# Reordering the delta-rule preparations and three weight-half edges in an eight-core encoder step

### Which function is being tuned?

```python
x = x + 0.5 * swiglu_ffn(x, ffn1...)            # first FFN
h = norm(x); proj = h @ w_in                    # q, k, v, gates of two mixers
# mixer A: band attention.  mixer B: gated delta rule, in blocks:
decay = exp(where(incl, gc[:, None] - gc[None, :], -inf))
kbeta = kc * bc[..., None]
a_mat = where(strict, (kbeta @ kc.T) * decay, 0) + eye
u, w  = triangular_solve(a_mat, [vc * bc, kbeta * exp(gc)])
kdec  = kc * exp(gc[-1:] - gc)[..., None]       # the "decayed keys"
s = s * glast + kdec.T @ v_n                    # scan over blocks
x = x + (sigmoid(gA) * (ya @ wa) + sigmoid(gB) * (ob @ wb)) @ w_mix_out
x = x + cross_attention(norm(x), mk, mv); mk, mv = norm(mem) @ wk, norm(mem) @ wv
y = norm(x + 0.5 * swiglu_ffn(x, ffn2...))
```

### What was edited?

In the delta rule the three gate products of a wave move behind its last group. The decayed keys kd are made by ScalarE in four per-tile activations after kbe, and `scaled` is signalled after kbe alone. The waits for the attention's end, the memory products and their stores move to the second group (VectorE keeps one wait for the attention's end before its first group's preparation).

```diff
-            for i, g in enumerate(groups):
+            for g in groups:
+                if g == GROUPS[1]:
+                    pe.wait_ge(k.ya_ready, 2)
+                    pe.wait_ge(k.mem_read, MEM_UNITS)
                 prepare(g)
-                if i >= len(groups) - EARLY_GATES:
-                    gate(gate_beside(w, i))
+            for i in range(EARLY_GATES):
+                gate(EARLY_GATES * w + i)
...
         def values(g):
             act.activation(vb, self.wide(self.bank("vt", g), n, P), ACT.Copy).then_inc(k.vb_made, 1)
+            act.wait_ge(k.scaled, group_no(g))
+            for j in range(4):
+                m = act.activation(kd[:, j, :], self.bank("kt", g)[0:n, j * P:(j + 1) * P], ACT.Copy, scale=k.dk[0:n, f0 + j:f0 + j + 1])
+            m.then_inc(k.vb_made, 1)
...
-            for dst, field in ((kbe, k.t2), (kd, k.dk)):
-                m = dve.tensor_tensor(dst, ...)
-            m.then_inc(k.scaled, 1)
+            dve.tensor_tensor(kbe, self.wide(self.bank("kt", g), n, P),
+                              k.t2[0:n, f0:f0 + 4]...).then_inc(k.scaled, 1)
...
+                if g == GROUPS[1]:
+                    memory_stored(k, dve)      # likewise on ScalarE
                 prepare(g)
```

```diff
+        upper_half(k, act, 9)
+        self.gate(act, 1, 3)
+        upper_half(k, act, 10)
+        self.upper(act, 1, 3)
         norm.upper(act, 0, T3)
         norm.upper(act, 0, T4)
-        upper_half(k, act, 9)
-        upper_half(k, act, 10)
-        self.gate(act, 1, 3)
-        self.upper(act, 1, 3)
...
                         for n in READY:
+                            if n == 0 and p == 2 * TURNS - 1:
+                                upper_half(k, act, down_half(TURNS - 1, 1, 1))
                             self.upper(act, p, n)
...
         for w in range(H_KV + 2, H_SHARED):
             upper_half(k, act, w)
-            if w == H_KV + 3:
-                k.norm2.square(act, 3)
+        k.norm2.upper(act, 1)        # stood ahead of these halves
+        k.norm2.square(act, 3)
```

More of the change, by code:

```diff
@@ L1056, in scalar @@
             for w in range(down_half(t, 0, 0) + LEAD - 1, down_half(t, 1, 1) + LEAD + 1):
-                if w < H_KV:
+                if w < H_KV - 1:
                     upper_half(k, act, w)
@@ L1066, in scalar @@
             k.norm2.root(act, n)
-        k.norm2.upper(act, 1)
     def add_u2(self, dve, p, z):
@@ L1158, in vector @@
         self.lower(dve, 1, 2)
-        norm.lower(dve, 0, T3)
-        norm.lower(dve, 0, T4)
         self.direct_hidden(dve, 1, 3)
@@ L1187, in vector @@
                     step(dve, m)
-                if t == 0 and i in (RING, 2 * RING):
-                    norm.lower(dve, 1, (T3, T4)[i // RING - 1])
+                if t == 0 and i % 4 == 3 and i < 16:
+                    norm.lower(dve, i // 8, (T3, T4)[i // 4 % 2])
                 dve.wait_ge(k.dense_done, down_job(t, i) + 1)
@@ L1295, in tensor @@
                 kv_product(u, n)
-                if (n, u) == (0, 1):
+                if (n, u) == (0, 2):
                     k.norm2.quarter_sums(pe, 3)
-                if (n, u) == (0, 2):
+                if (n, u) == (1, 0):
                     k.norm2.sums(pe, 3)
@@ L1401, in scalar @@
                 kv_evacuate(u, n)
-                if n == 0 and u == 1:
-                    k.norm2.fold(act, 3)
+                if n == 0 and u == 0:
                     k.norm2.upper(act, 2)
                 if n == 0 and u == 2:
+                    k.norm2.fold(act, 3)
+                if n == 1 and u == 0:
                     k.norm2.root(act, 3)
-            if n == 0:
+            if n == 1:
                 k.norm2.upper(act, 3)
@@ L1472, in vector @@
         k.norm2.wait(dve, k.n_split, 1)
+        k.norm2.scale(dve, 2)
         k.norm2.lower(dve, 1)
-        k.norm2.scale(dve, 2)
         k.norm2.lower(dve, 2)
@@ L1864, in slot_filler @@
     return "pa", slot - last - 1
-def gate_beside(w, i):
-    return EARLY_GATES * (w + 1) - len(WAVES[w]) + i
 def gate_place(i):
@@ L1880, in bank_jobs @@
     for w, groups in enumerate(WAVES):
-        for i, g in enumerate(groups):
+        for g in groups:
             jobs += [("gc", g), ("gram", g)] + [("qk", g)] * (g in OWN_GROUPS) + [("kt", g), ("vt", g)]
-            jobs += [("gate", gate_beside(w, i))] * (i >= len(groups) - EARLY_GATES)
+        jobs += [("gate", EARLY_GATES * w + i) for i in range(EARLY_GATES)]
         jobs += [("ys", g) for g in groups]
@@ L1946, in released @@
             eng.wait_ge(k.scaled, group_no(g))
+            if kind == "kt":
+                eng.wait_ge(k.vb_made, 2 * group_no(g))
         elif kind == "vt":
-            eng.wait_ge(k.vb_made, group_no(g))
+            eng.wait_ge(k.vb_made, 2 * group_no(g) - 1)
         elif kind == "ys":
@@ L2137, in tensor @@
         pe.wait_ge(k.l2_done, len(L2_ITEMS))
-        pe.wait_ge(k.ya_ready, 2)
-        pe.wait_ge(k.mem_read, MEM_UNITS)
         for w, groups in enumerate(WAVES):
-            for i, g in enumerate(groups):
+            for g in groups:
+                if g == GROUPS[1]:
+                    pe.wait_ge(k.ya_ready, 2)
+                    pe.wait_ge(k.mem_read, MEM_UNITS)
                 prepare(g)
-                if i >= len(groups) - EARLY_GATES:
-                    gate(gate_beside(w, i))
+            for i in range(EARLY_GATES):
+                gate(EARLY_GATES * w + i)
             for job in last_beside_ring(("ys", groups[0])):
@@ L2274, in values @@
         def values(g):
-            n, vb = size(g), self.buffers(g)[8]
+            n, kd, vb = size(g), self.buffers(g)[7], self.buffers(g)[8]
+            f0 = self.tiles(g)[0][2]
             act.wait_ge(k.kv_turned, group_no(g))
             act.activation(vb, self.wide(self.bank("vt", g), n, P), ACT.Copy).then_inc(k.vb_made, 1)
+            act.wait_ge(k.scaled, group_no(g))
+            for j in range(4):
+                m = act.activation(kd[:, j, :], self.bank("kt", g)[0:n, j * P:(j + 1) * P], ACT.Copy, scale=k.dk[0:n, f0 + j:f0 + j + 1])
+            m.then_inc(k.vb_made, 1)
         def pack(l, g, x):
@@ L2283, in scalar @@
         act.wait_ge(k.outs, 16 * 4)
-        memory_stored(k, act)
         def copy_own(w, slot):
@@ L2293, in scalar @@
             for i, g in enumerate(groups):
+                if g == GROUPS[1]:
+                    memory_stored(k, act)
                 prepare(g)
@@ L2296, in scalar @@
                     values(groups[i - 1])
-                if i >= len(groups) - EARLY_GATES:
-                    gate(gate_beside(w, i), ACT.Copy)
             values(groups[-1])
+            for i in range(EARLY_GATES * w, EARLY_GATES * (w + 1)):
+                gate(i, ACT.Copy)
             for g in groups:
@@ L2367, in prepare @@
             n, no = size(g), group_no(g)
-            nt, _, _, _, _, dt, kbe, kd, _ = self.buffers(g)
+            nt, _, _, _, _, dt, kbe, _, _ = self.buffers(g)
             f0 = self.tiles(g)[0][2]
@@ L2388, in prepare @@
             dve.wait_ge(k.kv_turned, no)
-            for dst, field in ((kbe, k.t2), (kd, k.dk)):
-                m = dve.tensor_tensor(dst, self.wide(self.bank("kt", g), n, P),
-                                      field[0:n, f0:f0 + 4].unsqueeze(2).to_broadcast([n, 4, P]), ALU.mult)
-            m.then_inc(k.scaled, 1)
+            dve.tensor_tensor(kbe, self.wide(self.bank("kt", g), n, P),
+                              k.t2[0:n, f0:f0 + 4].unsqueeze(2).to_broadcast([n, 4, P]), ALU.mult).then_inc(k.scaled, 1)
         def scan(w, slot):
@@ L2417, in vector @@
         dve.wait_ge(k.pre_act, 6)
-        dve.wait_ge(k.ya_ready, 2)
         dve.wait_ge(k.masks_loaded, 16 * MASK_LOADS)
         dve.wait_ge(k.outs, 16 * 4)
-        memory_stored(k, dve)
         for w, groups in enumerate(WAVES):
             arguments(groups[0])
+            if w == 0:
+                dve.wait_ge(k.ya_ready, 2)
             for i, g in enumerate(groups):
@@ L2426, in vector @@
                     arguments(groups[i + 1])
+                if g == GROUPS[1]:
+                    memory_stored(k, dve)
                 prepare(g)
```

### Where does the old version spend its time?

One profiled execution on the slowest core, in us unless ns is written; L12 is line 12 of the kernel. 1 busy time (PEld: TensorE's weight loads), 2 busy tenths in 40 slices (PEclk: granted clock), 3 DMA queues, 4 the chain that ended last, 5 costly groups with the idle time before them and its releaser, 6 DMA issues.

```text
span 1460.5 us, 27808 instructions; the slowest of 8 cores (1455.1 to 1460.5 us)
## 1 busy us (share of the span) xinstructions
PE 1427.5 (98%) x11373; PEld 1364.3 (93%) x11373; DVE 643.1 (44%) x1405; ACT 413.4 (28%) x879; POOL 499.7 (34%) x422
## 2 busy tenths in 40 slices
PE   8999999999999999999999999999989999999998
PEld 6999999999999999999989997968878899989998
DVE  4855453535545453554583923443175833220001
ACT  5533233132313313231351221353252421020001
POOL 1255546464554646455534663020041300000000
PEclk8999999999999999999999999899999989898899
DMA  6112121120312122021211114873210045847773
GB/s 190 44 30 73 38 59 37 51 74 23 73 37 59 33 56 71 25 73 37 73 30 37 51 60 138 251 224 125 91 45 30 23 145 165 282 149 239 240 246 123
DMA packets 56477, 140.58 MB, mean 96 GB/s; under 512 B 7120, under 2 KB 14608, under 8 KB 55328
## 3 DMA queue, kind: packets, MB, share of 16 engines
q1 hardware_dynamic: 49904, 122.58, 28.3%
q0 software_dynamic: 2368, 11.13, 2.6%
q10 hardware_dynamic: 4080, 5.08, 1.0%
HBM read 133.09 MB, written 5.67 MB: 95 GB/s over the span
## 4 chain that ended last, share of the span: by engine, by line
PE 92%; DVE 3%; issue 1%; ACT 1%; POOL 1%; DMA 0%; SPq 0%; DVEq 0%; ACTq 0%; POOLq 0%
PE psum L861 27%; PE psum L482 26%; PE psum L681 16%; PE psum L2852 3%; PE psum L1331 2%; PE psum L1228 2%; PE psum L2115 1%; PE psum L2122 1%; PE psum L2704 1%; PE psum L2096 1%; PE psum L881 1%; PE psum L1646 1%; PE psum L1670 1%; PE psum L2179 1%; PE psum L2183 1%
## 5 line engine op out<-in xcount | busy, mean ns | idle before, releaser
L610 POOL TENSOR_TENSOR w_lo<-w_raw,w_hi 128x512 fp32r<-128x512 f32 x204 | 276.6, 1366 | 355.3 <-ACT w_hi L580 348.8
L1192 DVE SCALAR_TENSOR_TENSOR x<-psum,x 128x260 f32<-128x260 f32 x352 | 145.7, 427 | 85.9 <-PE psum L482 85.9
L861 PE MATMUL psum<-bh,w_hi 128*128 128x260 f32 x1120 | 180.6, 283 | 0.0
L861 PE MATMUL psum<-bh,w_lo 128*128 128x260 f32 x1120 | 179.5, 282 | 0.0
L861 PE MATMUL psum<-bl,w_hi 128*128 128x260 f32 x1120 | 178.7, 281 | 0.0
L580 ACT ACTIVATE w_hi<-w_raw 128x512 fp32r<-128x512 f32 x176 | 105.4, 625 | 236.1 <-PE psum L482 162.3
L861 PEld LDWEIGHTS psum<-bh,w_hi 128*128 128x128 f32 x1120 | 153.4, 188 | 1.5
L861 PEld LDWEIGHTS psum<-bl,w_hi 128*128 128x128 f32 x1120 | 152.8, 189 | 0.0
L861 PEld LDWEIGHTS psum<-bh,w_lo 128*128 128x128 f32 x1120 | 152.7, 188 | 0.0
L482 PE MATMUL psum<-h_hi,w_hi 128*128 128x260 f32 x704 | 143.7, 285 | 6.2 <-POOL w_lo L610 6.2
L482 PE MATMUL psum<-h_hi,w_lo 128*128 128x260 f32 x704 | 142.0, 283 | 0.0
(11 more groups left out here) (412 smaller groups left out, 2311.9 us busy)
## 6 DMA issues: line engine op xcount, KB each, us to landing
plain<-plain_units SPq DMA_DIRECT2D x142, 512.0 KB, 4.7
w_raw<-units SPq DMA_DIRECT2D x164, 256.0 KB, 3.8
x<-xt SPq DMA_DIRECT2D x6, 520.0 KB, 11.2
ka_out<-ka ACTq DMA_DIRECT2D x1, 1312.0 KB, 4.7
bias<-bias_in POOLq DMA_DIRECT2D x2, 640.0 KB, 10.8
bias<-bias_in POOLq DMA_DIRECT2D x1, 1280.0 KB, 13.2
x<-xt SPq DMA_DIRECT2D x4, 260.0 KB, 4.6
mem<-memt POOLq DMA_DIRECT2D x1, 1024.0 KB, 9.8
```

Source lines behind the costliest of these rows:

```text
L610: pool.tensor_tensor(k.w_lo[PLACES[w]][:, :], half_fp32(k, w)[:, :], k.w_hi[PLACES[w]][:, :].bitcast(F32), ALU.subtract)\
L861: mm = pe.matmul(out, (k.w_lo if part == 2 else k.w_hi)[s][:, cols], (k.bl if part == 1 else k.bh)[z][j][:, c, :], start=(first and part = ...
L1192: dve.scalar_tensor_tensor(out=x, in0=k.ps[down_bank(t, i)][:, 0:BLK], scalar=0.5, in1=x, op0=ALU.mult, op1=ALU.add).then_inc(k.x_added, 1)
```

### What were the times without the change?

| what | value |
|---|---|
| median of 3 runs | 1477.14 us |
| profiled execution, its own time | 1462.32 us |
| its span (slowest core) | 1460.5 us; cores 1455.1 to 1460.5 |
| PE (TensorE matmul) busy | 1427.5 us, 98% |
| DVE (VectorE) / ACT (ScalarE) / POOL (GpSimd) busy | 643.1 / 413.4 / 499.7 us |
| chain that ended last | PE 92%, DVE 3%, ACT 1%, POOL 1% |
| 1050 to 1100 us, PE busy | 44.73 of 50 us |
| 1100 to 1150 us, PE busy | 45.84 of 50 us |
| 700 to 760 us, PE busy | 57.04 of 60 us |

### What was predicted before the run?

TensorE, busy for 98% of the span, was taken to bound the kernel. The delta preparations' 7.6 us and the edges' 4.0 us summed to 11.6 us less, so 1465.5 us, between 1461 and 1471.

### Faster or slower?

Faster: a run takes 0.73% less time than it did.

The kernel takes 1466.26 us after the change (median of 5 runs, 1463.59 to 1468.93) where it took 1477.14 us before (1474.73 to 1478.06). The ratio is 0.9927, with a 95% interval of 0.9912 to 0.9943: about 10.9 us less. The forecast was 11.6 us less.

A forecast was written before the change was run, and what follows sets the result against it.

The forecast's parts named there:

- TensorE bounds, so idle time won is time won: Whole kernel: TensorE is busy 98% of the span, so only its idle time can be won; 11.6 us in all.
- Gates behind cover the last latencies instead of standing between preparations: Delta preparations: gates run while the last group's nt and GpSimd's work finish, covering that latency; within the 7.6 us.
- VectorE paces these groups: Delta preparations: without kd, VectorE's work per group shrinks about 0.6 us, to near TensorE's 2.7 to 3.0 us.
- I leave about 2 us as waits ... and take 7.6 us: Delta preparations: of 9.6 us TensorE waits, about 2 us stay for nt and ScalarE's kd; 7.6 us gained.
- I take 1.5 and 2.5 us: Edges: waits for lower weight halves, 1.6 us at first turn's down products, 3.0 us before projections; 4.0 us gained.
- GpSimd ends ahead of the product: Edges: with upper halves made sooner, GpSimd finishes lower weight halves before TensorE's product; behind the 1.5 and 2.5 us.
- The moved lower parts fit between VectorE's additions: Lower parts of T3 and T4, moved, fit between VectorE's additions; no size of its own given.
- The rival, each group's chain laid open for 14 us: Delta preparations without gates between: some 2 us for each of seven groups, about 1480 us; chance of slower 0.05.

The follow-up runs named there:

- The Delta part alone: The kernel before with only the first block of the change (gates, kd, waits for the memory): 1430.20 us, ratio 0.9940.
- All three edges alone: The kernel before with only the second block of the change (orders at the three edges), the delta rule as before: 1437.88 us, ratio 0.9996.

### Why the prediction held in its sum, and not in its steps

The forecast was 1465.5 us, 11.6 us less; measured were 1466.26 us, 10.9 us less. The main cause of the gain is the Delta preparations, and in them the three gate products of each wave moved behind its last group. The Delta part alone took the kernel to 0.9940 of its time (0.9921 to 0.9959), some 8.6 us; moving the gates alone, with all else as before, gave 0.9966 (0.9954 to 0.9978), some 4.9 us (3.4 by the medians); and putting the gates back between the groups in the changed kernel left 0.9989 (0.9980 to 0.9998). Before, a gate product stood ahead of the next group's spreading of the decay sums, so TensorE waited for VectorE ahead of the gate and VectorE for TensorE behind it. Core 4 before, TensorE's rows and then VectorE's:

```profile
1055.60 2.23 PE L681 MATMUL psum<-tmp,plain 128*128 128x144 f32 x16 [1.29 <-DVE nt L2384]
1057.66 1.05 PE L2037 MATMUL psum<-upto,g 128*128 128x128 f32 x8
```

```profile
1058.76 1.13 DVE L2362 SCALAR_TENSOR_TENSOR dt<-psum,ngc,masks 128x128 f32<-128x128 f32 x4 [1.89 <-PE psum L2037]
```

The waits for the attention's end and the stored memory, moved to the second group, brought the rest of the first wave's gain, by subtraction; that move was not run alone.

**TensorE bounds, so idle time won is time won: held.** TensorE was busy 98% before and after. From the last attention transpose to the first inversion product it needed 26.9 us before and 22.3 after, in the second wave 28.4 and 26.2 (core 4). Of these 6.8 us, 0.5 came back between the two stretches; the rest reached the end.

**Gates behind cover the last latencies instead of standing between preparations: held, and it is the main term.** With the gates alone moved, the second wave's stretch fell to the 26.25 us of the whole change on all cores. The waits of the gates for VectorE (2.7 and 1.3 us) and of the first solving products for GpSimd (0.6 us) went.

**"VectorE paces these groups", so taking kd off it pays about 0.6 us a group: this step failed.** With kd back on VectorE the stretches were the same to 0.03 us and the kernel took 0.9931 of before, against 0.9927. The four activations take 1.14 us on ScalarE where VectorE's one operation took 0.68, and they stand behind the value copy, at the end of the chain that frees the bank; TensorE's waits for VectorE's nt (2.9 us) and kd (0.7) only became waits for ScalarE's kd (1.7) and VectorE's nt (1.6). Before the change VectorE did not pace these groups, as it stood idle for 1.89 us and later 3.21 us until TensorE had spread the next sums (core 4). With the gates behind it ran without a gap where it made kd, but its decay arguments started 3.41 and 4.88 us apart whether it made kd or not. The change moved one operation of a chain through three engines to another engine of the same chain.

**"I leave about 2 us as waits ... and take 7.6 us": mis-sized twice, in opposite directions.** The waits left are 4.4 us where 2 were forecast, so only some 6 us went of 10.5 (the 9.6 us that the forecast counted and 0.9 us of small ones). But the time fell by more than that on three of the eight cores, by a term that the forecast did not have: TensorE's clock. Before, after idle waits of 1.32 and 0.67 us in the second wave, the granted clock stood at 0.50 for the gate product that followed, which took 3.86 instead of 2.23 us on one of the three; without those waits the three gates take 6.15 us in one piece on every core. The Trainium skill, "TensorE: Matmul & The Clock Gate", section "What's actually happening", says that "the default state is throttled, and activity releases the throttle"; the trace agrees on those three cores, with 0.50 behind the idle stretch and 1.00 in the unbroken one, while on the other five the clock stayed at 1.00 behind the same waits. So the two stretches give 6.2 to 8.0 us according to the core, less the 0.5 us between them, and the timed comparison 8.6 (5.9 to 11.4).

**At the edges, "I take 1.5 and 2.5 us": failed at the last of the three edges.** All three edges alone gave 0.9996 of the time (0.9981 to 1.0011), 0.6 us instead of 4.0, but in that kernel's profile the clock fell at a gate product on seven of eight cores, and the figure is unsure by 2 us either way. The first two edges did as forecast: the first one's 1.6 us of waiting went on all cores, of the second's 1.6 us 0.9 is left, and with the last edge in its old order the kernel took 1427.26 us, against 1430.20 us with all three edges old: 2.9 us less. At the last edge, from the second turn to the projections, the wait of 1.4 us went on six cores and became 3.0 and 4.4 us on two, where GpSimd's last four lower halves took 11.4 us instead of 7.15. The stretch of this edge fell from 20.4 to 18.8 us on core 4 and rose to 23.7 and 23.8 on those two. In the new order these lower halves start beside VectorE's scalings, and one of the two engines is held up: either the scalings (7.43 us, harmless) or the halves (the longest 3.51 us, where the median over the run on that core is 1.29). The metric is the slowest core, and in the profile after it is core 3, one of the two. With this edge put back, the kernel took 0.9924 of before, no worse than the whole change. What stood behind the forecast, "GpSimd ends ahead of the product", took GpSimd's time for a half as fixed.

**The moved lower parts fit between VectorE's additions: held.** From 60 to 110 us, where these parts are now made, TensorE waits for no lower half and for none of these parts.

**The rival, each group's chain laid open for 14 us: did not come.** The waits that stand between the groups are 0.3 to 0.9 us each, 3.6 us in all.

So the sum came out within 0.7 us partly by luck: in the delta preparations (7.6 us forecast, 8.6 measured alone) too many waits stayed and a fall of the clock that nobody had counted went, and of the 4.0 us at the edges the last one gave nothing.

### What carries over to other kernels?

When a long product that depends on nothing stands between latency-bound preparations, try it behind the last of them: there it covers the latency of the whole chain's end, and no half-filled gap is left ahead of it that can cost clock as well. Before moving an operation to a less busy engine, ask whether that engine lies on the same chain; if it does, the wait may change its name and not its length, as it did here. And when two engines that read the same memory are brought side by side, take neither's duration from its undisturbed rows, and look at the slowest core rather than at one good one.

### What did the runs show of the hardware?

**The clock can fall on waits of about a microsecond, on some cores only.** With the gates between the groups, a gate product took 3.4 to 3.9 us instead of 2.23 on three of eight cores in the kernel before and in the changed kernel with the gates put back, and on seven of eight in the second wave with the edges alone changed; the granted clock was 0.50 and 0.55 in the two that were read (core 2 before, core 1 with the gates put back). With the gates behind and the waits for the attention and the memory moved it stayed at 1.00 in both waves on all 32 core profiles of the changed kernel and of three variants of it. With the gates behind alone it fell in the first wave on five of eight cores, on four of them behind waits of 1.53 or 1.54 us and 0.17 us (0.56 from 1056 to 1058 us on core 2). Why one core falls and its neighbour with the same waits does not is not shown.

**VectorE and GpSimd side by side have two outcomes.** With the new order of the last edge, VectorE's eight scalings of 128x260 and GpSimd's four lower halves of 128x512 start 0.9 us apart on all eight cores of the changed kernel. On six of them the halves took 5.83 to 5.85 us (1.48 us each on core 4) and the scalings 7.43 to 7.45; on two the halves took 11.38 and 11.40 us and the scalings 3.28 (0.48 us each). On core 3 the first half began at 744.55 us and ended at 748.06, the scalings ended at 746.91. On six of the seven cores with long halves the clock fell behind TensorE's wait for them. Over all runs with the new order it was 7 of 32 core profiles that had the long halves; in the old order, where the halves start beside VectorE's lower part and meet the scalings later, they took 7.15 to 7.17 us in 32 of 32.

The Trainium skill, "SBUF — State Buffer", section "Who interferes with whom", says that these two engines share a port pair to the on-chip memory (SBUF) as an exclusive lock, that a VectorE instruction with two inputs from it contends with a GpSimd instruction that reads it, and that "issue order, not op shape, decides who blocks". The trace agrees that one side is held and the other is not. A first half that ends 1.15 us after the last of the scalings, when the median half on that core takes 1.29 us, looks held over several scalings and not over one. The order in which the two series start is the same on all eight cores, the scalings 0.9 us ahead, so it does not decide the side by itself; what does is not shown.
